# Reordering VectorE's small steps in the sparse-attention projection stage, and splitting its block additions

## The diff under test

In VectorE's program alone: each pair's `unit_rms` comes one step later, at the head of the next even step (the one of pair 9 behind step 11); the block additions go from four instructions of 64 x 480 elements to eight of 64 x 240, with one dimension less; the three steps of `cmp_maximum` follow directly on the additions of `cmp_scores`, which for the second half puts them ahead of `f1_inverse(11)`; and the two copies of the cumulative gates move from ahead of the next stage's loop into its second step, behind that step's scores and weight split.

```diff
--- before.py
+++ after.py
@@ -2401,8 +2401,8 @@
 
             def f1(j):
                 ahead = next_weights("f1")
-                if j < 12 and j % 2 and j > 1:
-                    unit_rms(j - 2)
+                if j < 12 and j % 2 == 0 and j > 2:
+                    unit_rms(j - 3)
                 if j == 6:
                     compressed_keys()
                 if j < 12 and j % 2 == 0 and j > 0:
@@ -2419,11 +2419,12 @@
                     V.wait_ge(*pe.at("cw1", 1))
                 for u in range(2):
                     p = slice(64 * u, 64 * u + 64)
-                    for lh in range(2):
-                        src = kcv[p, 2 * e:2 * e + 2, 16 * lh:16 * lh + 240].rearrange("p a (c l) -> p l a c", l=16)
-                        pb = pos[p, 16 * lh:16 * lh + 16].unsqueeze(2).unsqueeze(3).to_broadcast([64, 16, 2, 15])
-                        dst = bk[p, 16 * lh:16 * lh + 16, 30 * u:30 * u + 30].rearrange("p l (a c) -> p l a c", a=2)
-                        ve.tensor_tensor(dst, src, pb, ALU.add).then_inc(*dve.up(*[("blocks", e)] * ((u, lh) == (1, 1))))
+                    for aa in range(2):
+                        for lh in range(2):
+                            src = kcv[p, 2 * e + aa, 16 * lh:16 * lh + 240].rearrange("p (c l) -> p l c", l=16)
+                            pb = pos[p, 16 * lh:16 * lh + 16].unsqueeze(2).to_broadcast([64, 16, 15])
+                            o = 30 * u + 15 * aa
+                            ve.tensor_tensor(bk[p, 16 * lh:16 * lh + 16, o:o + 15], src, pb, ALU.add).then_inc(*dve.up(*[("blocks", e)] * ((u, aa, lh) == (1, 1, 1))))
 
             def compressed(e):
                 V.wait_ge(*pe.at("hidT", e))
@@ -2476,11 +2477,8 @@
                     V.wait_ge(*pe.at("cs", t))
                     ve.tensor_tensor(pc[:, 8 * u:8 * u + 8, 0:15], ps_of(("cs", t, u))[:, 0:120].rearrange("p (n c) -> p n c", c=15),
                                      bias.rearrange("p (n c) -> p n c", c=15), ALU.add).then_inc(*dve.up(("cs", t, u)))
-
-            def cmp_maximum(t):
-                pc, cst = pcs[:, t, :, :], csts[:, t, :, :]
                 pv = pc[:, :, 0:15]
-                V.wait_ge(*dve.at("cs", t, 1))
+                V.wait_ge(*dve.now())
                 ve.tensor_reduce(cst[:, 0, :], pv, AX, ALU.max).then_inc(*dve.up())
                 V.wait_ge(*dve.now())
                 ve.tensor_tensor(pv, pv, cst[:, 0, :].unsqueeze(2).to_broadcast([128, 16, 15]), ALU.subtract).then_inc(*dve.up())
@@ -2566,11 +2564,10 @@
             for j in (9, 10):
                 f1(j)
             cmp_scores(0)
-            cmp_maximum(0)
             f1(11)
+            unit_rms(9)
             cmp_scores(1)
             f1_inverse(11)
-            cmp_maximum(1)
             cmp_weigh(0)
             compressed_values2()
             dve.note("f1")
@@ -2611,15 +2608,17 @@
                         V.wait_ge(*dve.now())
                     ve.scalar_tensor_tensor(dst[:, d:T], ps[:, 0:T - d], wcol[:, 3 - d:4 - d], dst[:, d:T], ALU.mult, ALU.add).then_inc(*dve.up(*[("f2", j)] * (d == 3)))
 
-            V.wait_ge(*pe.at("gcum"))
-            ve.tensor_copy(gcum[:, 0:16], ps_of("gcum")[:, 0:16]).then_inc(*dve.up())
-            ve.tensor_scalar(gcum[:, 16:24], ps_of("gcum")[:, 16:24], -1.0, None, ALU.mult).then_inc(*dve.up("gcum"))
             step = 2
             for s, j in enumerate(F2):
                 if STEPS2[s]:
                     attn_head(step)
                 head_sums(s - 1)
                 weights("f2")
+                if s == 1:
+                    V.wait_ge(*dve.at("gg", 1))
+                    V.wait_ge(*pe.at("gcum"))
+                    ve.tensor_copy(gcum[:, 0:16], ps_of("gcum")[:, 0:16]).then_inc(*dve.up())
+                    ve.tensor_scalar(gcum[:, 16:24], ps_of("gcum")[:, 16:24], -1.0, None, ALU.mult).then_inc(*dve.up("gcum"))
                 if s == 13:
                     V.wait_ge(*act.at("kroot"))
                     ve.reciprocal(ksum[:, :, :], ksum[:, :, :]).then_inc(*dve.up())
```

## The program it belongs to

```python
q = (rmsnorm(q.reshape(B, S, NSA_HEADS, d), q_norm) * (d ** -0.5)).reshape(B, S, G, R, d)
# compress_blocks: 15 overlapping blocks of 32 tokens, one every 16, plus a position table
blk = t[:, idx] + pos_emb[:, None, :]
kc = rmsnorm(gelu(blk @ w1) @ w2, kn_cmp)             # and vc without the norm
s_c = einsum('bsgrd,bcgd->bgrsc', q, kc) - slopes * dist_c
p_c = softmax(where(dist_c >= 0, s_c, NEG)) * any_valid
o_slc, o_win = ...                                    # use rmsnorm(k_s), rmsnorm(k_w)
# gated_deltanet, later: gc = cumsum(g) per chunk of 64, decay = exp(gc_i - gc_j)
```

## Where the time went without the edit

| what | value |
|---|---|
| median of 3 runs | 1127.59 us (1125.78 to 1129.53) |
| profiled execution | 1125.78 us, span 1124.0 us |
| TensorE (PE) busy | 1101.1 us, 98% of the span |
| VectorE (DVE) busy | 808.6 us, 72% |
| ScalarE (ACT) busy | 589.1 us, 52% |
| GpSimd (POOL) busy | 152.1 us, 14% |
| chain that ended last | PE 89%, DVE 5%, ACT 3% |
| mean granted TensorE clock | 0.995 |
| TensorE's waits from 535 to 660 us | 0.7 us for ScalarE's line 1823, 0.3 us for VectorE's line 2341, 0.3 us for ScalarE's line 1779 |

### One profiled run, no edit

One profiled execution on the slowest core, in us unless ns is written; L12 is line 12 of the kernel. 1 busy time (PEld: TensorE's weight loads), 2 busy tenths in 40 slices (PEclk: granted clock), 3 DMA queues, 4 the chain that ended last, 5 costly groups with the idle time before them and its releaser, 6 DMA issues.

```text
span 1124.0 us, 23779 instructions
## 1 busy us (share of the span) xinstructions
PE 1101.1 (98%) x10103; PEld 1043.6 (93%) x10103; DVE 808.6 (72%) x1412; ACT 589.1 (52%) x1099; POOL 152.1 (14%) x157
## 2 busy tenths in 40 slices
PE   8898999999999999999999999999999999999998
PEld 2686999999998999999999888889999999999998
DVE  6898888898887766545686787868545677776553
ACT  2636655445455445554466677664335556555342
POOL 0062100000111000011100365625300002000000
PEclk9999999999999999999999999999999999999999
DMA  9966299888893576550752432332035555855610
GB/s 389 390 237 216 85 364 362 315 342 332 313 362 113 220 282 247 188 175 24 267 190 108 151 113 76 113 113 77 4 98 170 186 187 213 320 194 190 217 52 15
DMA packets 32222, 225.09 MB, mean 200 GB/s; under 512 B 3570, under 2 KB 4722, under 8 KB 5106
## 3 DMA queue, kind: packets, MB, share of 16 engines
q1 hardware_dynamic: 30530, 220.94, 52.9%
q10 hardware_dynamic: 1584, 2.62, 0.7%
HBM read 222.50 MB, written 1.05 MB: 199 GB/s over the span
## 4 chain that ended last, share of the span: by engine, by line
PE 89%; DVE 5%; ACT 3%; DMA 1%; issue 1%; POOL 0%; ACTq 0%; POOLq 0%; DVEq 0%
PE bank L580 24%; PE bank L582 23%; PE bank L581 23%; PE bank L599 1%; DMA sb_ring<-in_ada 1%; PE bank L1142 1%; PE bank L1111 1%; PE bank L1120 1%; DVE sb_wlo L2055 1%; PE bank L1310 1%; PE bank L608 1%; ACT sb_whi L1468 1%; PE bank L1328 1%; PE bank L1324 1%; PE bank L675 1%; PE bank L680 1%
## 5 line engine op out<-in xcount | busy, mean ns | idle before, releaser
L580 PE MATMUL bank<-sb_xh,sb_whi 128*128 128x256 f32 x1480 | 416.7, 282 | 1.2 <-ACT sb_vsw L1823 0.7
L581 PE MATMUL bank<-sb_xl,sb_whi 128*128 128x256 f32 x1480 | 409.6, 277 | 0.0
L582 PE MATMUL bank<-sb_xh,sb_wlo 128*128 128x256 f32 x1480 | 409.6, 277 | 0.0
L2055 DVE TENSOR_TENSOR sb_wlo<-sb_ring,sb_whi 128x1024 fp32r<-128x1024 f32 (+1 forms) x185 | 229.4, 1245 | 102.7 <-ACT sb_whi L1468 102.5
L580 PEld LDWEIGHTS bank<-sb_xh,sb_whi 128*128 128x128 f32 x1480 | 277.9, 188 | 7.9 <-issue 4.4
L581 PEld LDWEIGHTS bank<-sb_xl,sb_whi 128*128 128x128 f32 x1480 | 277.8, 188 | 0.1
L582 PEld LDWEIGHTS bank<-sb_xh,sb_wlo 128*128 128x128 f32 x1480 | 277.5, 188 | 0.0
L1468 ACT ACTIVATE sb_whi<-sb_ring 128x1024 fp32r<-128x1024 f32 (+1 forms) x185 | 194.2, 1053 | 97.1 <-PE bank L582 81.9
L2055 DVE TENSOR_TENSOR sb_wlo<-sb_more,sb_whi 128x1024 fp32r<-128x1024 f32 x108 | 131.4, 1227 | 61.5 <-ACT sb_whi L1468 61.5
L580 PE MATMUL bank<-sb_hh,sb_whi 128*128 128x256 f32 x608 | 168.4, 277 | 0.0
L582 PE MATMUL bank<-sb_hh,sb_wlo 128*128 128x256 f32 x608 | 167.8, 276 | 0.0
(11 more groups left out here) (425 smaller groups left out, 1855.5 us busy)
## 6 DMA issues: line engine op xcount, KB each, us to landing
sb_more<-in_w SPq DMA_DIRECT2D x34, 1024.0 KB, 5.8
sb_ring<-in_w SPq DMA_DIRECT2D x32, 1024.0 KB, 6.1
sb_ring<-in_adaT SPq DMA_DIRECT2D x24, 1024.0 KB, 7.0
sb_ring<-in_f SPq DMA_DIRECT2D x22, 1024.0 KB, 4.9
sb_more<-in_adaT SPq DMA_DIRECT2D x20, 1024.0 KB, 8.8
sb_ring<-in_gn SPq DMA_DIRECT2D x8, 1024.0 KB, 4.8
sb_ring<-in_gd SPq DMA_DIRECT2D x8, 1024.0 KB, 4.8
sb_ring<-in_up SPq DMA_DIRECT2D x8, 1024.0 KB, 8.2
```

Of the source, the lines that this page charges most:

```text
L580: te.matmul(out, wh, rh, start=start, stop=False, skip_group_check=skip)
L581: te.matmul(out, wh, rl, start=False, stop=False, skip_group_check=skip)
L582: return te.matmul(out, wl, rh, start=False, stop=stop, skip_group_check=skip)
L2055: ve.tensor_tensor(lo, x, hi.bitcast(F32), ALU.subtract).then_inc(*lo_dve.up(n))
```

## On the chip

Slower: a run takes 0.76% more time than it did.

The changed kernel takes 1134.26 us (median of 7, 1131.44 to 1142.13), the kernel before beside it 1127.41 us (median of 7, 1125.78 to 1129.53): ratio 1.0076, 95% interval 1.0051 to 1.0099. The two medians differ by 6.85 us; the ratio, which is not their quotient, stands for some 8.6 us. The profiled execution has a span of 1134.5 us against 1124.0, 10.5 us more.

The account below looks back on a forecast made before the run. TensorE, busy in 98% of the span, was taken to bound the kernel; four new waits, 0.9 + 0.7 + 1.2 + 1.5 = 4.3 us, a little perhaps taken back, gave 1131.4 us, range 1128.3 to 1133.6.

Parts of the forecast that it names:

- the sum: TensorE's new waits added up: 0.9 + 0.7 + 1.2 + 1.5 = 4.3 us, giving 1131.4 us.
- the little that was to come back: At the wait ahead of the gates' stage: a little of the 4.3 us may be taken back, no size given.
- Head sums of step 6: They take the bank of the fourth head's scale, freed at 583.4 but wanted at 582.1 to 582.4: about 0.9 us.
- First compressed scores: Ahead of them, a like hold by a normalization's two products, at most 0.87 us, estimated at 0.7 us.
- Last spread (step 11): Its reciprocal and spread follow products, score additions and maximum steps, so near 612.0 instead of before 610.86: about 1.2 us.
- Bank of the cumulative gates: Freed after the split ending at 634.4, not at 627; first weighed scores' transposes at 632.89 likely take it: about 1.5 us.
- splitting the block additions costs nothing by itself: Same number of elements, and TensorE reads the blocks long after they are ready: worth nothing by itself.

## Review

### Why the prediction was right in its direction and too small in its size

The forecast was 1131.4 us, in a range of 1128.3 to 1133.6: the time before plus 4.3 us of new waits for TensorE, of which a little was to come back. Measured were 1134.26 us beside 1127.41 us.

- **The main cause.** VectorE's moved steps stand behind work that TensorE doesn't need yet, so TensorE, busy for 98% of the span, waits five times anew: 0.41, 1.46, 0.86, 0.88 and 1.63 us, 5.24 us in the profile. Most of it hangs on the moved normalizations: with these alone put back the kernel took 1.0026 of the time before, where the changed kernel took 1.0076 and, measured again, 1.0091. On top of the waits TensorE's granted clock falls more often. Where the changed kernel was measured again, its mean span was 9.6 us above that of the kernel before: some 6.3 us at equal clock plus some 3.4 us by the lower mean clock (0.9903 against 0.9943, at the 0.85 us for 0.001 by which the spans of single executions follow it).
- **The step that failed: the sum had waits alone.** It took every matmul behind a wait at the speed it had before, and put the clock at nothing without a reason, though the profile of the kernel before has its clock at the lower level for some 3.4 us at 34, 144 and 536 us. In the changed kernel's profile the clock was at its lower level for some 3.4 us behind the wait of 1.46 us and for some 6.8 us from the wait of 0.88 us on, and the same work took 1.59 and 2.75 us longer there, 4.34 us. The waits themselves were put too low as well, at 4.3 us against 4.83 for the four that were forecast and 5.24 for all five. The wait of 0.65 us for ScalarE's line 1823 in the kernel before is gone, the little that was to come back. The Trainium skill, TensorE: Matmul & The Clock Gate, Part 1, gives the gate that follows TensorE's activity two levels, 1.2 and 2.4 GHz. The trace agrees, with 0.50 or 1.00 in each microsecond save those in which it changes.
- **That the waits pull the clock down** is borne out, not proved wait by wait. With idle products in four of the waits the mean clock was 0.9943 over 12 executions; with three of them open, on the same chip, it was 0.9913 over 10. The changed kernel itself has no run on record on that chip; elsewhere its mean clock was 0.9906 over 40 executions and 0.9903 over 6. But single executions differ: one kept its clock behind the wait of 1.4 us and lost it behind that of 0.9. And a kernel with no new wait (the kernel before with the block additions alone split) had the low clock from 608.5 to 615.8 us, behind a run of narrow matmuls, with TensorE busy throughout. So a fall in this stretch needs no wait; that the waits make falls more frequent is what the mean clocks say, and how they do it is not shown.
- **Head sums of step 6 (TensorE's eight matmuls of 128x2), forecast 0.9 us: 1.46 us.** The mechanism was right, a bank freed by a normalization that now stands behind VectorE's split. But the rows already gave more than 0.9: the two products of the normalization would end at 583.4, and TensorE had started the head sums at 582.12. In addition VectorE reached that split 1.36 us later than before (582.67 against 581.31), and TensorE the work ahead of the head sums only 0.99 us later (582.84 against 581.85). VectorE was late because the first pair's normalization (0.87 us, at 577.41) now follows the block additions, themselves some 0.2 us longer, and holds up the compressed hidden values and, through them, ScalarE. The same normalization gave the unpriced wait of 0.41 us at the spread of step 5 (four transposes that read what VectorE copies right after it).
- **First compressed scores, held by another normalization, forecast 0.7 us: 0.86 us. Last spread (step 11), held by the maximum steps, 1.2 us: 0.88 us. Bank of the cumulative gates, freed late by VectorE's copies, 1.5 us: 1.63 us.** All three came where they were forecast, the last because the transposes of the first weighed scores do take the bank that the copies hold: with the copies back in their place that wait was gone, and with the normalizations back it was the largest left. The last spread is held by the normalization ahead of it too: with the normalizations back its wait was 0.34 us.
- **That splitting the block additions costs nothing by itself was right.** With it alone the kernel took 1.0002 of the time before (0.9984 to 1.0019) and TensorE had no new wait, though each group takes 4.1 us in place of 3.85. The Trainium skill, VectorE: DVE Perf Modes, "The TRN2 errata", says that each instruction pays a fixed cost, so many small ones pay it often. The trace agrees: 995 ns for 480 elements and 574 ns for 240 give an estimate of 153 ns an instruction that don't go with the elements (2 x 574 - 995), if an element takes the same time in both shapes.
- **What was shown and what stays open.** The waits were shown by putting back their causes: with the normalizations back the kernel took 1.0026 of the time before, with the gates' copies back 1.0064, with everything changed 1.0076 and 1.0091 on two occasions. Open is what the order of the maximum steps costs: putting it back gave 1137.62 us beside 1134.88 us for the changed kernel, with 6 executions each that spread over 8 us, and 0.3 us less at equal clock, which is within their scatter. Open is also the microsecond or more by which the loss at equal clock (6.3 us) exceeds the sum of the waits (5.24 us). In these runs it goes with the moved normalizations, for a reason that is not shown: with these back the loss at equal clock is 1.7 us and the new waits 1.98 us, with the gates' copies back 3.8 us and 2.6 us.

### What to carry to other kernels

Where one engine is busy nearly all the time, follow each moved step of the others to the buffer that it frees and to the turn in which that buffer is taken again; here the waits that were worked out from the trace before came within 0.6 us each, and the one at a step that was not followed was missed. Then give the clock a term of its own: look at the granted clock in windows of a microsecond in the kernel before, and widen the range by what a fall costs there. Here that was some 3.4 us on the mean beside 5.24 us of waits. Judge such a change by the clocks and spans of many executions, since one profile shows only one execution.

### What the runs showed of the hardware that was not expected

- TensorE's clock fell with no idle time at all: from 608.5 to 615.8 us it was at 0.54 on average with TensorE busy for all 7.30 us, in a kernel with no new wait (block additions alone split), behind 32 matmuls of 64x15 and 8 of 128x2.
- The same kernel's executions spread with it: 40 of the changed kernel had mean clocks from 0.984 to 0.997 and spans from 1140.3 down to 1127.8 us, while 35 of the kernel before had 0.990 to 0.998.
- The block additions cost 1.75 ns for each further element, (995 - 574) / 240, an estimate from two shapes, where the subtraction of the maximum in the same stage takes 410 ns for 240 elements in all.
